# A two-block transformer layer chain: head scales inside the projection, delta-rule work reordered, expert returns begun early

### Which function is being tuned?

```python
kk = heads(k * k_k)
kk = kk * lax.rsqrt(jnp.maximum(jnp.sum(kk * kk, axis=-1, keepdims=True), 1e-12))
q_x = rms_norm(heads(z_x[6]), q_g) * scale
k_x = rms_norm(heads(z_x[7]), k_g)
...
def step(s, inp):                      # delta rule, run over 64-token chunks
    s_kk = einsum('bhvk,bhk->bhv', s, kk_t)
    s = s * w_t - s_kk * (kk_t * a_t) + v_t * k_t
...
x = x + m_x[5] * moe(h2_x, ...)        # expert outputs are gathered back to tokens
x = layer_norm(x)                      # start of the second block
z = x @ w_in_2                         # the mixers' projection
```

### Which lines change?

1. `linear` takes the head scales' parts as hooks beside its tiles. Gate jobs use banks 0 to 2 only; the sums use bank 3 and the spreading banks 4 to 7. Each of ten blocks' sums goes to one 32-column quarter of the array, and is spread from one 32-row quarter. Squares are held in gate buffers that are not yet filled. Roots and reciprocals of all blocks are taken together. Constants are loaded earlier, attention's mask and bias within `linear`.
2. `delta`: the query copies go from ScalarE to VectorE; the blend moves from round 1 to round 2; both directions' operands come behind the last round.
3. `moe`: return products of the first four slots are issued ahead of the last one's; the norm's sums are accumulated by TensorE in place of VectorE.
4. `mixers`: the first weight tile is split ahead of the activations; GpSimd forms three of eight low halves; the first job waits for them one by one.

```diff
 def linear(...):
-    NB = 8
+    FEW = 3
+    home = [j % 8 if j < few else (j - few) % FEW for j in range(len(jobs))]
+    before = [max((i for i in range(j) if home[i] == home[j]), default=None) for j in range(len(jobs))]
...
+                    if js[-1] == of_tile[tile][-1]:
+                        scales[1](S, pe, tile, emptied)
...
+                    scales[2](S, act, n, filled)
...
+                    scales[3](S, dve, n)
...
+GROUPS = (range(0, 4), range(4, 8), range(8, SQUARES))
+SUMS_AT, SPREAD_AT, SCALED_AT = (13, 14, 15), (18, 19, 20), (19, 20, 21)
...
+    quarter = lambda n: slice(32 * (n % 4), 32 * (n % 4) + 32)
...
+    def sums(S, pe, tile, emptied):
+        for g, group in enumerate(GROUPS):
+            if tile == SUMS_AT[g]:
...
+                pe.wait_ge(S["head_squares"], group[-1] + 1)
+                for q in range(2):
+                    for n in group:
+                        ins = pe.matmul(bank[3][quarter(n), 0:SEQ], pick[:, 2 * (n // 4) + q, :],
+                                        held(n)[:, q * SEQ:(q + 1) * SEQ], start=(g == q == 0),
+                                        stop=(q == 1 and n >= SQUARES - 4))
+                ins.then_inc(S["head_sums"], 1)
+            if tile == SPREAD_AT[g]:
...
+                for q in range(2):
+                    for n in group:
+                        ins = pe.matmul(bank[4 + n % 4][:, q * SEQ:(q + 1) * SEQ], back[quarter(n), 2 * (n // 4) + q, :],
+                                        root[quarter(n), :], start=True, stop=True)
+                ins.then_inc(S["head_spread"], 1)
...
+    def squares(S, act, tile, filled):
+        for g, group in enumerate(GROUPS):
+            if tile == SUMS_AT[g] - 1:
+                for n in group:
...
+        if tile == SUMS_AT[-1] + 1:
+            act.wait_ge(S["head_raised"], 1)
+            act.activation(root, root, ACT.Sqrt, scale=limits[:, 1:2], bias=limits[:, 2:3]).then_inc(S["head_root"], 1)
...
 def delta(C, Z, W, B):
...
+                    if s == 1:
+                        for d in range(2):
+                            query_out(d)
+                    if s == 2 and not last:
                         for d in range(2):
                             blend(step + 1, d)
-                    if s == 3 and not last:
-                        operands(step + 1, 0)
...
                 if not last:
-                    operands(step + 1, 1)
+                    for d in range(2):
+                        operands(step + 1, d)
...
 def moe(C, A, h2, rw, rb, xT, mod):
...
                     if kind == U3 and e == PASSES - 1:
+                        pe.wait_ge(S["sum_high"], 2 * (SLOTS - 1))
+                        pe.wait_ge(S["sum_low"], 2 * (SLOTS - 1))
+                        pe.wait_ge(S["misc_out"], MISC + 1)
+                        back_early(0)
+                        back_early(1)
                         turn_hidden(e)
+                        back_early(2)
+                        back_early(3)
+                back_early(4)
+                back_early(5)
+                for c in range(2):
+                    pe.wait_ge(S["sum_high"], 2 * (SLOTS - 1) + c + 1)
+                    pe.wait_ge(S["sum_low"], 2 * (SLOTS - 1) + c + 1)
+                    for k in range(4 * c, 4 * c + 4):
+                        back_late(k)
+                    if c == 0:
+                        back_early(6)
+                        back_early(7)
...
 def mixers(...):
...
+                for k in range(LOW_P):
+                    pool.wait_ge(S["acts_high"], k + 1)
+                    pool.tensor_tensor(xh[:, 1, k, :], xT[:, k, :], xh[:, 0, k, :].bitcast(F32), ALU.subtract)\
+                        .then_inc(S["acts_low_p"], 1)
...
-                keep_busy(pe, C, bank[7][:, :], 4)
-                pe.wait_ge(S["acts_low"], KT)
+                keep_busy(pe, C, bank[7][:, :], 1)
...
+                L(dve.tensor_copy(w2[:, 1, 0, :], C.ring[:, 0, COLUMNS[1]]))
+                low(0)
+                for k in range(LOW_P, KT):
```

More of the change, by code:

```diff
@@ L172, in channel_tiles, with linear @@
     return [(src[:, k, :], halves[:, 0, k, :], halves[:, 1, k, :]) for k in range(KT)]
-def linear(C, name, tiles, jobs, kt=KT, extra=None, ahead=(), lead=None, head=None, ring=RING, beside=None):
+def linear(C, name, tiles, jobs, kt=KT, extra=None, ahead=(), lead=None, head=None, ring=RING, beside=None, few=None, scales=None):
     nc = C.nc
@@ L194, in linear, with emptied, filled @@
     out_of = {"a": "taken_by_act", "v": "taken_by_dve"}
-    NB = 8
+    FEW = 3
+    home = [j % 8 if j < few else (j - few) % FEW for j in range(len(jobs))]
+    before = [max((i for i in range(j) if home[i] == home[j]), default=None) for j in range(len(jobs))]
+    def emptied(pe, b):
+        i = max(i for i in range(few) if home[i] == b)
+        S.wait(pe, out_of[by[i]], upto[by[i]][i])
+    def filled(eng, j):
+        for e in "av":
+            S.wait(eng, out_of[e], upto[e][j])
     def arrived(eng, n):
@@ L202, in where @@
         _, _, cols, turned, _, _, n, _, _, _ = jobs[j]
-        return C.bank[j % NB][0:cols if turned else n, 0:n if turned else cols]
+        return C.bank[home[j]][0:cols if turned else n, 0:n if turned else cols]
     with ExitStack() as local:
@@ L222, in _ @@
                     beside[0](S, sp, n)
-                for dst, src in ahead:
-                    sp.dma_start(dst, src).then_inc(S["ahead"], 16)
-                S.wait(sp, "ahead", 16 * len(ahead))
+                    if n == AHEAD_AT:
+                        for dst, src in ahead:
+                            sp.dma_start(dst, src).then_inc(S["ahead"], 16)
+                sp.wait_ge(S["ahead"], 16 * len(ahead))
+                scales[0](S, sp)
             @block.tensor
@@ L246, in _ @@
                     for j in js:
-                        if j >= NB:
-                            S.wait(pe, out_of[by[j - NB]], upto[by[j - NB]][j - NB])
+                        if before[j] is not None:
+                            i = before[j]
+                            S.wait(pe, out_of[by[i]], upto[by[i]][i])
                     for k in range(kt):
@@ L431, in opening @@
     return loads, sums, rows, gains
[L434 to L446, removed]
-    bank = C.bank
[L448 to L466, removed]
-                    for q in range(2):
[L468 to L544, removed]
@@ new lines, with head_scales, loads, scaled @@
+ROWS1 = 3 * NH
+SQUARES = 10
+GROUPS = (range(0, 4), range(4, 8), range(8, SQUARES))
+SUMS_AT, SPREAD_AT, SCALED_AT = (13, 14, 15), (18, 19, 20), (19, 20, 21)
+def head_scales(C, Z, Q, kk, held, root, jobs, later):
+    bank = C.bank
+    pick, back, limits = Q["pick"], Q["back"], Q["limits"]
+    quarter = lambda n: slice(32 * (n % 4), 32 * (n % 4) + 32)
+    wide = lambda a, n: a[:, 2 * n:2 * n + 2, :].rearrange("p a c -> p (a c)")
+    def loads(S, sp):
+        sp.wait_ge(S["rest"], 2 * MOD_REST)
+        for dst, src in later:
+            sp.dma_start(dst, src).then_inc(S["later"], 16)
+        sp.wait_ge(S["later"], 16 * len(later))
+    def sums(S, pe, tile, emptied):
+        for g, group in enumerate(GROUPS):
+            if tile == SUMS_AT[g]:
+                if g == 0:
+                    emptied(pe, 3)
+                    pe.wait_ge(S["ahead"], Q["ahead"])
+                pe.wait_ge(S["head_squares"], group[-1] + 1)
[6 more added lines that the diff above has]
+            if tile == SPREAD_AT[g]:
+                if g == 0:
+                    for b in range(4, 8):
+                        emptied(pe, b)
+                    pe.wait_ge(S["head_inverse"], 1)
+                else:
+                    pe.wait_ge(S["head_scaled"], group[0])
+                for q in range(2):
[7 more added lines that the diff above has]
+                for n in group:
+                    if n >= 6:
+                        act.wait_ge(S["head_sums"], (n - 6) // 4 + 1)
+                    if n < 2:
+                        filled(act, jobs["q"] + 2 * n + 1)
+                        act.activation(held(n), wide(Z["q"], n), ACT.Square).then_inc(S["head_squares"], 1)
+                    elif n < 6:
+                        filled(act, jobs["kb"] + n - 2)
+                        act.activation(held(n), Z["kb"][:, n - 2, :], ACT.Square).then_inc(S["head_squares"], 1)
+                    else:
+                        filled(act, jobs["k"] + n - 6)
+                        act.activation(held(n), Z["k"][:, n - 6, :], ACT.Square, scale=C.v["k_k"][:, n - 6:n - 5])\
+                           .then_inc(S["head_squares"], 1)
+        if tile == SUMS_AT[-1] + 1:
+            act.wait_ge(S["head_raised"], 1)
+            act.activation(root, root, ACT.Sqrt, scale=limits[:, 1:2], bias=limits[:, 2:3]).then_inc(S["head_root"], 1)
+    def scaled(S, dve, tile):
+        if tile == SUMS_AT[-1] + 1:
+            dve.tensor_scalar(C.v["q_g"], C.v["q_g"], HD ** -0.5, None, ALU.mult).then_inc(S["q_gain"], 1)
```

(106 more changed lines are left out.)

87 lines of the change are left out of this document (38 added, 49 removed).

### What does the profiler show before the change?

The page is one execution under the profiler, slowest core; times in us unless marked ns, Lnnn a source line. Parts: engine busy times, 40 slices in busy tenths (PEclk is TensorE's granted clock), DMA queues, the critical chain, the costliest instruction groups (busy, mean ns, idle before and its releaser), DMA issues. The chain is left out here.

```text
span 2941.2 us, 45583 instructions
## 1 busy us (share of the span) xinstructions
PE 2581.1 (88%) x18150; PEld 1833.3 (62%) x18150; DVE 1987.0 (68%) x4124; ACT 1180.6 (40%) x2302; POOL 686.0 (23%) x599
## 2 busy tenths in 40 slices
PE   7997787989999899998998777879999999777887
PEld 5895677778888688984553323338998555333333
DVE  5554776569999656577777777655656777777764
ACT  4234564358888444532222222234453222222222
POOL 0001110000005000014444444510000444444442
PEclk9999999989999999999999999999999999999988
DMA  7641000349999443369999999984335999999997
GB/s 306 248 171 44 3 4 4 123 181 372 371 373 366 174 142 119 131 253 422 421 416 421 422 421 421 421 332 145 126 144 216 419 421 420 421 421 422 421 421 287
DMA packets 122567, 835.81 MB, mean 284 GB/s; under 512 B 15370, under 2 KB 20396, under 8 KB 21748
## 3 DMA queue, kind: packets, MB, share of 16 engines
q0 software_dynamic: 77600, 564.43, 46.4%
q1 hardware_dynamic: 44756, 268.48, 24.1%
HBM read 831.54 MB, written 1.05 MB: 283 GB/s over the span
## 5 line engine op out<-in xcount | busy, mean ns | idle before, releaser
L3126 PE MATMUL bank<-uv_rows,z_o 128*128 128x512 f32 x872 | 423.7, 631 | 84.5 <-ACT z_o L3254 84.3
L3469 DVE CUSTOM_DVE_ANT_0 uv_rows<-uv_rows,ring 128x1024 f32<-128x1024 f32 x218 | 265.6, 1224 | 159.4 <-DMA uv_rows<-in_peer_uv,peer_index 159.4
L3126 PEld LDWEIGHTS bank<-uv_rows,z_o 128*128 128x128 f32 x872 | 172.2, 202 | 312.8 <-issue 203.5
L3006 POOL DMA_INDIRECT uv_rows<-in_peer_uv,peer_index x218 | 251.6, 1154 | 394.2 <-PE bank L3126 239.3
L3126 PE MATMUL bank<-query_weights,z_o 128*128 128x512 f32 x544 | 270.6, 648 | 50.9 <-ACT z_o L3254 50.8
L3126 PE MATMUL bank<-z_mg,z_o 128*128 128x512 f32 x528 | 257.4, 632 | 62.8 <-ACT z_o L3254 62.8
L3248 ACT ACTIVATE peer_gelu<-peer_act 128x4 f32<-128x4 f32 (+2 forms) x134 | 27.5, 205 | 702.3 <-DVE peer_act L3469 702.3
L1827 DVE TENSOR_TENSOR moe_halves<-ring,moe_halves 128x1024 fp32r<-128x1024 f32 x240 | 285.5, 1221 | 29.8 <-ACT moe_halves L1751 27.5
L3254 ACT ACTIVATE z_o<-square,peer_wts 128x128 f32<-128x128 f32 x512 | 164.4, 390 | 255.5 <-DVE peer_wts L3483 240.3
L1751 ACT ACTIVATE moe_halves<-ring 128x1024 fp32r<-128x1024 f32 x240 | 248.9, 1060 | 42.4 <-PE bank L154 42.3
L2660 DVE TENSOR_TENSOR x_weights<-ring,x_weights 128x1024 fp32r<-128x1024 f32 x116 | 140.6, 1224 | 157.9 <-ACT x_weights L2500 157.5
(11 more groups left out here) (646 smaller groups left out, 5504.2 us busy)
## 6 DMA issues: line engine op xcount, KB each, us to landing
ring<-in_moe SPq DMA_DIRECT2D x96, 1024.0 KB, 6.6
ring<-in_w_in SPq DMA_DIRECT2D x80, 1024.0 KB, 4.9
ring<-in_mod_rows SPq DMA_DIRECT2D x16, 1024.0 KB, 4.9
ring<-in_w_out SPq DMA_DIRECT2D x12, 1024.0 KB, 8.6
ring<-in_mod_w SPq DMA_DIRECT2D x8, 1024.0 KB, 11.0
ring<-in_w_branch SPq DMA_DIRECT2D x8, 1024.0 KB, 8.6
query_weights<-in_peer_wq SPq DMA_DIRECT2D x8, 1024.0 KB, 11.5
ring<-in_peer_wq SPq DMA_DIRECT2D x6, 1024.0 KB, 6.5
```

The lines of the kernel that those rows point to most:

```text
L3006: pool.indirect_dma_start(out=row(j), out_offset=None, in_=A["peer_uv"], in_offset=bass.IndirectOffsetOnAxis(ap=index[:, g, k:k + 1], axis ...
L3126: ins = pe.matmul(bank[2 * t + c][:, :], diag[:, q % 2, i, :], row(j)[:, D + c * 512:D + (c + 1) * 512], start=(j % (PH * TOPK) == 0), sto ...
L3469: dve.tensor_tensor_reduce(u, u, xtok[:, t, :], 1.0, 0.0, ALU.mult, ALU.add, acts[:, g % 2, j % TOPK:j % TOPK + 1]).then_inc(S["dots"], 1)
```

### How fast was the old version?

| | |
|---|---|
| median of 3 runs | 2937.69 us (2935.97 to 2938.73) |
| the profiled execution: time, span | 2942.93 us, 2941.2 us |
| PE, DVE, ACT, POOL busy | 88%, 68%, 40%, 23% of the span |
| granted TensorE clock, mean | 0.955 of full speed |
| gates (190 to 218 us): PE, DVE, ACT busy | 28.00, 11.03, 11.43 of 28 us |
| delta rule (330 to 480 us): PE, DVE, ACT busy | 119.63, 105.33, 83.05 of 150 us |

### Faster or slower?

The kernel now needs 0.76% less time.

The changed kernel takes 2914.25 us (median of 4 runs, 2910.52 to 2920.97) against 2938.03 us before (4 runs, 2935.97 to 2938.73): a ratio of 0.9924, with a 95% interval of 0.9907 to 0.9941. That is 23.8 us less.

A forecast was written before the change was run, and what follows sets the result against it. Stages run one after another, so each of four places counts for what moves its own stage's end. Gains of 13, 8, 7 and 4 us sum to 32: 2937.7 - 32 = 2906 us, between 2891 and 2921.

The forecast's parts named there:

- the head scales: Between last gate and attention: moving the separate 19.6 us stage beside the gates' jobs gains 13 us.
- the held-up jobs: Gate jobs in the projection, held up by three banks and ScalarE's extra work: 2 us allowed.
- the way to a slower kernel that I had named: Head scales: eight gate tiles wait 4.5 us each, quarters do not overlap (18 us); 2953 us; chance of slower 0.04.
- The other half: Gate tiles in the projection: added ScalarE and VectorE work makes each of eight wait 4.5 us for its weights.
- Delta rule: Delta rule's four steps: moved copies and operands save 2.5 us each, less 2 us returning at steps' ends: 8 us.
- Expert stage: End of the expert stage: early return products and a root wait shorter by about 1.5 us gain 7 us.
- the mixers: Start of two mixer layers: splitting the activations over two engines gains about 2 us in each, 4 us.

### Why was the prediction nearly right, and where it was not?

The forecast was 2906 us, 32 us less, between 2891 and 2921; 2914.25 us was measured, 23.8 us less. Two traces, one of each kernel, differ by 28.5 us, of which 4.9 are the profiled execution of the kernel before, which lay that much above its median.

**The main cause: the head scales no longer stand in a stage of their own, and their products run on four quarters of the array at once.** With the head scales alone put back in their own stage the kernel took 2920.83 us, 6.6 us more than the changed kernel. I had forecast 13 us: 19.6 us for the stage, less 4.5 us of products and 2 us of gate jobs held up. In the two traces attention starts 12.4 us earlier (239.27 to 226.88 us), but part of that is chance: with the separate stage put back it starts at 235.44 us, 8.6 later than in the changed kernel and not 12.4. So 13 was too much. The stretch from the last value tile to the last gate grew by 7.6 us, of which the six groups of picking and spreading products are 6.6, and ScalarE's squares and root and the three banks at most 1. So the held-up jobs were over-priced and the products under-priced: a group that fills only two quarters costs as much as a full one. With the head scales left in the projection but their products over the full array, the six groups took 18.2 us and the kernel 2926.53 us, and attention came as late as with the separate stage (63.4 us behind the last value tile, against 63.6 and 65.3; 53.5 with quarters). Quarters that do not overlap were half of the way to a slower kernel that I had named; here they were made not to overlap, and nearly the whole gain of the move was gone. The other half, gate tiles that wait 4.5 us each for their weights, did not come. Groups of 16 products took 3.62 us over the full array and 1.07 and 1.15 on quarters, a factor of 3.4 and 3.1. The Trainium skill ("TensorEngine Tiling (Array Packing)", section "Theoretical Speedup") states up to 4x for a dimension of 32; this case's trace stays below that.

**Delta rule, forecast 8 us, measured 8.3 between the two traces; that they agree is partly luck.** The changed code took 224.9 to 226.7 us in five executions and 231.0 in a sixth, where the mean granted clock was 0.95 as in the kernel before (234.3 us): at that clock only 3.3 us are gained. By steps the two traces gain 3.1, 1.3 and 4.7 us and lose 0.8 in the last, where I had taken 2.5 us in each. The third step is the firm part, 57.9 us before and 52.5 to 53.8 in the six; the first took 64.5 to 68.2 in them against 67.5. The wait behind ScalarE's query copies shrank by 0.8 us, from 2.63 to 1.83, as VectorE's sums, which stand behind its copies, now end it. With the copies alone given back to ScalarE the wait was 2.61 us again and the kernel took 2917.76 us, 3.5 more, with executions that overlap. The wait of 1.89 us that I put down to VectorE's operands was misread: the profile names nothing that it waited for ("issue"), and with the operands moved it was still 1.58.

**Expert stage, forecast 7 us, measured 6.0 in the two traces.** The products that return expert results to their tokens now start early, and with the old stage put back alone the kernel took 2920.88 us, 6.6 us more. I had also forecast that VectorE's wait of 2.67 us for the root of the norm behind the experts would shrink by 1.5. It grew to 4.86, as VectorE's three adds became 16 instructions on TensorE, part of them at 1.2 GHz, which took 5.41 us; from the mean to the root it is 7.3 us before and after. The clock decided this: of six executions with the new stage four had these 7.3 us, and in the two where the 16 instructions ran at 2.4 GHz throughout (3.72 us) it was 5.6, so there the forecast gain came, 1.7 us, though VectorE's wait still read 3.18. Between the traces 1.6 us more are the last expert's down products, whose clock was low in the one execution profiled before and high with the old stage put back.

**The step that failed: the mixers, forecast 4 us, measured 0.2 between the traces for both layers.** I had counted on the activations' low halves, split over VectorE and GpSimd, for about 2 us a layer. The first job starts 1.8 us earlier but ends no earlier, because the change took away what it gave. It cut the filler products at the stage's start from four (3.67 us) to one, and TensorE now came to them after 3.03 us of idleness instead of 1.46; the job ran its first 3 us at a granted clock of 0.50, 1.2 GHz, where it had 1.00. And it split the low halves over two engines of which one slows the other: beside GpSimd VectorE took 0.94 us for each of three instead of 0.42, and 0.41 for the two behind them, so its five took 3.35 us where all eight had taken 2.77. With more filler on both sides the job ran at 2.4 GHz and 0.7 us came back; where the clock stayed low through the whole job, in three other runs, 0.9 to 1.0 us was lost against the kernel before. So the clock cost 0.7 to 1.8 us in the first layer. Even at 2.4 GHz 1.0 of the 1.8 us was missing, which I put down to the halves; all eight on VectorE again was not tried, so their share is not shown. The Trainium skill ("SBUF — State Buffer", section "SBUF: two separate sides") states that VectorE and GpSimd lock one pair of ports against each other when a VectorE operation reads two operands from this memory and a GpSimd operation reads it too. The trace agrees with it: both engines' subtractions read two such operands, and VectorE's are slow only while GpSimd's run.

**What is left.** The three parts put back alone cost 6.6, 3.5 and 6.6 us, 16.7 of the 23.8. The other 7.1 us, the delta rule's moved operands and blend among them, no run takes apart. The expert stage from its router products to the last hidden values, whose code is unchanged, gained 1.7 us in the two traces: the router products took 5.60 us instead of 6.98, as their first 1.4 us ran at a granted clock of 1.00 and not 0.50. In the other runs the stretch took 366.1 to 370.4 us, against 367.8 before and 366.1 after, so the 1.7 us are within chance.

### What carries over to other kernels?

Moving a small stage beside a TensorE-bound one only pays by what TensorE does not have to take along: price the moved products first, and let independent ones share the array, filling every quarter of a group, since a group that filled two quarters took as long here (1.06 us) as one that filled four (1.07). An earlier start of a stage is worth nothing until its first job also ends earlier: look at the granted clock of that job and at what feeds it, before filler is cut or work is given to a second engine that reads the same memory. When a change's terms are a few us each, check them by landmarks in several executions, as one trace can hold 5 us of chance.

### What did the runs show that I had not expected?

- The same projection code issued a 256-column product every 117.8 ns in the kernel before and every 113.3 ns in the run with the head scales apart, both at a granted clock of 1.00. Over the gates' sixteen jobs that is 1.7 us.
- The delta rule took 224.9 to 226.7 us in five executions of the same code and 231.0 in a sixth, whose mean granted clock over the stage was 0.95 instead of 0.97 or 0.98.
- The same 16 sums behind the experts took 3.72 us in two executions and 5.41 in the changed kernel's, behind the same wait of 1.92 us; the granted clock was 1.00 in the two and 0.68 in the other. What set it is not shown.
- Two quarters cost as much as four: 1.06 us for 8 instructions, 1.07 for 16.
